# Two transformer blocks on eight cores: all convolution products on GpSimd, and two plainer orders on TensorE

## The diff under test

GpSimd makes the tap products of all eight feature tiles, and VectorE only sums. The down product goes through the banks in the order 0 to 7 in every slot but the last (whose order stays), and waits for the last reads of the gate and up tiles before its first product. The four query rows are turned one after the other, ahead of the value products. The first block keeps its order.

```diff
--- before.py
+++ after.py
@@ -53,9 +53,6 @@
 
 TAPS = 31
 SWA_PAIRS = 8
-DOWN_ORDER = (2, 3, 6, 7, 0, 1, 4, 5)
-TAPS_ON_DVE = (3, 5, 7)
-TAPS_ON_POOL = [f for f in range(8) if f not in TAPS_ON_DVE]
 KV_HEADS = 2
 PAIRS_PER_KV = SWA_PAIRS // KV_HEADS
 PH = 8
@@ -395,11 +392,6 @@
 
             return ps[:, 1 if j else 0, :]
 
-        def tap_products(f):
-            windows = u[:, f, HALO - TAPS + 1:HALO - TAPS + 1 + OWN]
-            windows = bass.AP(windows.tensor, windows.offset, [list(windows.ap[0]), [1, OWN], [1, TAPS]])
-            return taps[:, f % 2, :, :], windows, v("conv2", f * TAPS, TAPS).unsqueeze(1).to_broadcast([P, OWN, TAPS])
-
         def tile(name, i):
             return TILE[name, i]
 
@@ -502,13 +494,15 @@
                 pool.tensor_tensor(u[:, f, :], u[:, f, :], glu_g[:, f % 4, :], ALU.mult).then_inc(sem("u_gated"), 1)
                 pool.wait_ge(sem("u_gated"), f + 1)
                 pool.tensor_tensor(u[:, f, 0:HALO], u[:, f, 0:HALO], v("halo", 0, HALO), ALU.mult).then_inc(sem("u"), 1)
-                if f in TAPS_ON_DVE:
-                    continue
                 pool.wait_ge(sem("u"), f + 1)
                 if f >= 2:
 
                     pool.wait_ge(sem("conv"), f - 1)
-                pool.tensor_tensor(*tap_products(f), ALU.mult).then_inc(sem("taps"), 1)
+                windows = u[:, f, HALO - TAPS + 1:HALO - TAPS + 1 + OWN]
+                windows = bass.AP(windows.tensor, windows.offset, [list(windows.ap[0]), [1, OWN], [1, TAPS]])
+                pool.tensor_tensor(taps[:, f % 2, :, :], windows,
+                                   v("conv2", f * TAPS, TAPS).unsqueeze(1).to_broadcast([P, OWN, TAPS]), ALU.mult
+                                   ).then_inc(sem("taps"), 1)
 
             pool.wait_ge(sem("mean_done"), 4)
             pool.memset(weighed[:, :, :], 0.0).then_inc(sem("zeroed"), 1)
@@ -1310,17 +1304,16 @@
                     window_mean(0)
                 split_tiles(g + 1, "fu", s, normed_parts)
 
+            pe.wait_ge(*tile_read("fg", FF_TILES - 1))
+            pe.wait_ge(*tile_read("fu", FF_TILES - 1))
             g0 = SLOT_OF["down"]
             for s in range(FF_TILES // 2):
                 slot_ready(g0 + s)
 
                 pe.wait_ge(sem("hid_low"), 2 * s + 2)
                 final = s == FF_TILES // 2 - 1
-                order = [(j, c) for c in range(KD) for j in range(2)] if final else [(j, c) for j in range(2) for c in DOWN_ORDER]
-                for n, (j, c) in enumerate(order):
-                    if s == 0 and n == DOWN_ORDER.index(0):
-                        pe.wait_ge(*tile_read("fg", FF_TILES - 1))
-                        pe.wait_ge(*tile_read("fu", FF_TILES - 1))
+                order = [(j, c) for c in range(KD) for j in range(2)] if final else [(j, c) for j in range(2) for c in range(KD)]
+                for j, c in order:
                     last = split_products(ps[:, c, :], g0 + s, j * D + c * P, hids[:, 2 * s + j, :, :], s == 0 and j == 0,
                                           final and j == 1)
                     if final and j == 1:
@@ -1395,7 +1388,7 @@
                 pe.wait_ge(sem("hw"), k + 1)
                 last = mm(bank("kv", 0)[:, 0:WIN], weights(g, k, 0), normed(k), start=(k == 0), stop=(k == KD - 1))
             last.then_inc(sem("tiles_done"), 1)
-            for s in range(2):
+            for s in range(4):
                 turn_rows("q2", s)
             for b in range(2):
                 w = min(P, WIN - b * P)
@@ -1405,8 +1398,6 @@
                               stop=(k == KD - 1))
                 last.then_inc(sem("tiles_done"), 1)
                 if b == 0:
-                    for s in (2, 3):
-                        turn_rows("q2", s)
                     pe.wait_ge(*tile_read("kv", 0))
                     mm(ps[:, PV, 0:WIN], perm, k2[:, :], start=True, stop=True).then_inc(sem("swapped"), 1)
             pe.wait_ge(sem("turned_out"), 4)
@@ -1903,16 +1894,8 @@
                 square_added(1, k)
             window_normed(2, "norm1")
 
-            def products_here(f):
-                dve.wait_ge(sem("u"), f + 1)
-                dve.wait_ge(sem("conv"), f - 1)
-                dve.tensor_tensor(*tap_products(f), ALU.mult).then_inc(sem("taps_here"), 1)
-
             def conv_sum(f):
-                if f in TAPS_ON_DVE:
-                    dve.wait_ge(sem("taps_here"), TAPS_ON_DVE.index(f) + 1)
-                else:
-                    dve.wait_ge(sem("taps"), TAPS_ON_POOL.index(f) + 1)
+                dve.wait_ge(sem("taps"), f + 1)
                 dve.tensor_reduce(conv[:, f, :], taps[:, f % 2, :, :], AX_X, ALU.add).then_inc(sem("conv"), 1)
 
             dve.wait_ge(sem("csin"), 1)
@@ -1942,13 +1925,9 @@
             conv_sum(1)
             dve.wait_ge(sem("sw_by_act"), 1 + SWA_PAIRS)
             dve.reciprocal(swst[:, 2, :], swst[:, 1, :]).then_inc(sem("sw_by_dve"), 1)
-            conv_sum(2)
-            for f in (3, 5):
-                products_here(f)
+            for f in range(2, 6):
                 conv_sum(f)
-                if f == 3:
-                    conv_sum(4)
-            products_here(7)
+
             conv_sum(6)
             conv_sum(7)
```

## The program it belongs to

```python
def swiglu(x, w_gate, w_up, w_down):
    return (jax.nn.silu(x @ w_gate) * (x @ w_up)) @ w_down

def conformer_conv(val, gate, conv_w, conv_b, ln_g, ln_b, w_conv_out):
    u = val * jax.nn.sigmoid(gate)
    up = jnp.pad(u, ((0, 0), (CONV_WIDTH_2 - 1, 0), (0, 0)))
    y = lax.conv_general_dilated(
        up, conv_w[:, None, :], window_strides=(1,), padding="VALID",
        dimension_numbers=("NWC", "WIO", "NWC"), feature_group_count=CONV_CH_2) + conv_b
    y = jax.nn.silu(layernorm(y, ln_g, ln_b))
    return y @ w_conv_out

def peer(h, w_pq, sub_keys, u_emb, v_emb):
    q = (h @ w_pq).reshape(B, S, PEER_HEADS, 2, PEER_DHALF)
...
    gate = jax.nn.softmax(best, axis=-1).astype(h.dtype)
...
        a = jax.nn.gelu(jnp.einsum("ced,cd->ce", u_emb[idx], hx), approximate=False)
        return jnp.einsum("ce,ced->cd", g * a, v_emb[idx])
```

## The kernel as it stood

| what | value |
|---|---|
| median of 3 runs | 672.8 us (672.46 to 673.23) |
| the profiled execution, its own time | 673.53 us |
| its span on the slowest core | 671.4 us (all cores: 660.7 to 671.4) |
| PE, DVE, ACT, POOL busy | 588.5, 398.1, 231.9, 146.4 us |
| the chain that ended last | PE 70%, DMA 16%, DVE 7% |
| a pair of matmuls of the down product, start to start | 0.29 us |
| the first gather is issued at | 457.6 us |
| convolution products (GpSimd, VectorE), sums (VectorE) | 4.15 us, 2.2 us; 2.2 us |

### Profiler output for the unedited kernel

How to read it: one execution, slowest core, us unless ns; L and a number is a source line. 1 busy time by engine, 2 the same in 40 slices (tenths; PEclk the granted TensorE clock), 3 DMA queues, 4 the chain that set the end, 5 groups by cost and what they waited for, 6 DMA issues and landing times.

```text
span 671.4 us, 10132 instructions; the slowest of 8 cores (660.7 to 671.4 us)
## 1 busy us (share of the span) xinstructions
PE 588.5 (88%) x4066; PEld 455.9 (68%) x4066; DVE 398.1 (59%) x750; ACT 231.9 (35%) x470; POOL 146.4 (22%) x144
## 2 busy tenths in 40 slices
PE   2999999999999999999999999994895997555664
PEld 1898899766999999999999989883621222111111
DVE  3747362463469999986443764247776664545444
ACT  4632452245554555534343726131211100000001
POOL 0000000000204444530013750014241442323200
PEclk9999999999999999999999998887675887999787
DMA  8931131233566666966899989995999999999994
GB/s 248 337 134 64 63 126 63 70 119 103 207 233 218 245 218 225 305 246 235 288 327 344 346 291 328 342 326 158 321 342 339 343 342 322 334 344 339 341 337 160
DMA packets 24399, 169.05 MB, mean 252 GB/s; under 512 B 2848, under 2 KB 2976, under 8 KB 4384
## 3 DMA queue, kind: packets, MB, share of 16 engines
q1 hardware_dynamic: 14848, 101.28, 44.2%
q0 software_dynamic: 9360, 67.11, 29.6%
q10 hardware_dynamic: 144, 0.01, 0.0%
HBM read 168.12 MB, written 0.26 MB: 251 GB/s over the span
## 4 chain that ended last, share of the span: by engine, by line
PE 70%; DMA 16%; DVE 7%; issue 2%; ACT 1%; another core or an unknown queue 1%; POOL 1%; SPq 0%; DVEq 0%; POOLq 0%
DMA gath<-in_experts,idx 15%; PE ps L1009 14%; PE ps L1355 9%; PE ps L997 7%; PE ps L1010 6%; PE ps L1069 5%; PE ps L1568 5%; PE ps L1038 5%; PE ps L1253 3%; PE ps L1557 3%; PE ps L1204 2%; DMA xT<-in_x 2%; PE ps L1269 1%; PE ps L1109 1%
## 5 line engine op out<-in xcount | busy, mean ns | idle before, releaser
L1568 PE MATMUL ps<-gath,weighed 128*64 128x512 f32 x256 | 83.0, 732 | 51.5 <-DVE weighed L2127 51.5
L2119 DVE CUSTOM_DVE_ANT_0 product<-gath,ps 128x1024 f32<-128x1024 f32 x64 | 78.2, 1221 | 58.6 <-DMA gath<-in_experts,idx 47.0
L1609 DVE TENSOR_TENSOR parts<-ring,parts 128x2048 fp32r<-128x2048 f32 x38 | 87.3, 2300 | 24.8 <-ACT parts L561 24.7
L1009 PE MATMUL ps<-hws,parts 128*128 128x384 f32 x352 | 101.3, 361 | 0.0
L1010 PE MATMUL ps<-hws,parts 128*128 128x192 f32 x352 | 88.4, 251 | 0.0
L528 POOL DMA_INDIRECT gath<-in_experts,idx x63 | 59.8, 950 | 123.1 <-PE ps L1568 98.0
L561 ACT ACTIVATE parts<-ring 128x2048 fp32r<-128x2048 f32 x38 | 72.4, 1908 | 31.7 <-PE ps L1010 19.4
L1568 PEld LDWEIGHTS ps<-gath,weighed 128*64 128x64 f32 x256 | 14.2, 152 | 81.5 <-DVE weighed L2127 78.7
L948 ACT ACTIVATE gelus<-dots 128x1 f32<-128x1 f32 x64 | 13.0, 203 | 160.3 <-DVE dots L2119 160.3
L1010 PEld LDWEIGHTS ps<-hws,parts 128*128 128x128 f32 x352 | 67.3, 191 | 0.0
L1009 PEld LDWEIGHTS ps<-hws,parts 128*128 128x128 f32 x352 | 66.1, 188 | 0.0
(11 more groups left out here) (285 smaller groups left out, 963.6 us busy)
## 6 DMA issues: line engine op xcount, KB each, us to landing
ring<-in_w_slots SPq DMA_DIRECT2D x83, 1024.0 KB, 7.5
extra<-in_w_slots SPq DMA_DIRECT2D x7, 1024.0 KB, 15.3
xT<-in_x SPq DMA_DIRECT2D x2, 512.0 KB, 10.5
xT<-in_x SPq DMA_DIRECT2D x1, 1024.0 KB, 13.1
bias<-in_rel_tiles SPq DMA_DIRECT2D x1, 1024.0 KB, 22.4
skT<-in_sub_keys SPq DMA_DIRECT2D x1, 1024.0 KB, 10.7
gath<-in_experts,idx POOLq DMA_INDIRECT x63, 25.7
cst<-in_cst SPq DMA_DIRECT2D x1, 512.0 KB, 18.8
```

Of the source, the lines that this page charges most:

```text
L1009: mm(to[:, 0:2 * WIN], high, x.rearrange("p a n -> p (a n)"), start=start, stop=False, skip_group_check=True)
L1568: last = mm(ps[OWN * half:OWN * half + OWN, 0, :], weighed[:, g % QUADS, :], gath[:, GATHER_BUFFERS[g % GATHERS], at:at + 512], start=Fals ...
L1609: dve.tensor_tensor(parts[:, BUFFER[g], :], ring[:, BUFFER[g], :], parts[:, HIGH[g], :].bitcast(F32), ALU.subtract).then_inc(sem("w_low"), 1)
L2119: dve.tensor_tensor_reduce(product[:, :], gath[:, b, 0:D], ps[:, SCORES + 2 * (g % 2):SCORES + 2 * (g % 2) + 2, :].rearrange("p a n -> p ( ...
```

## Timing with the edit

Change in run time: +0.50%.

The changed kernel takes 675.99 us (median of 4 runs, 675.66 to 677.29) against 673.01 us before. The ratio is 1.0050, 95% interval 1.0037 to 1.0062: 2.5 to 4.2 us slower. In some executions the cores of one die run some per cent slower whatever the program, and the medians and ratios here leave these executions out.

The account below looks back on a forecast made before the run. TensorE, busy nearly without a break from 290 to 407 us, sets the time, with full DMA engines behind it; +1.1, +1.4 and +1.5 us add up to +4.0 us: 676.6 us, range 673.8 to 679.2.

Parts of the forecast that it names:

- The convolution: End of the convolution: GpSimd's six products in a row from 375.82 end near 404.3; +1.5 us, nothing to hide it.
- The four turns in a row: Query rows: fourth turn can't start before about 353.6, value products started at 352.12; less 0.2 us, +1.4 us.
- The down product in bank order: Start of the down product: four product pairs of 0.29 us come later, after VectorE's last up tile read; +1.1 us.
- Nothing is given back: Gather stream, DMA engines at 1.00: delays before the first gather come out at the end, +4.0 us in all.
- The other side: Clock kept at 1.00 from 400 us to first routing by pauses: some 7 us back, about 670 us; faster 0.08.

## Review

### Why the prediction was right, and where a step of it missed

The prediction was a slowdown of 4.0 us to 676.6 us, as the sum of three new waits of TensorE, all passed on to the end. (4.0 us on top of 672.8 is 676.8, so the stated time is 0.2 us short of its own sum.) Measured were 675.99 us, with an interval of +2.5 to +4.2 us, and +3.7 us by the stretches of the trace. The main cause is what was forecast: TensorE sets the time from the feed-forward part to the first gather, the change makes it wait in three places, +0.6, +1.5 and +1.5 us, and behind them nothing has slack.

- **The convolution** was put at +1.5 us: GpSimd needs 4.15 us and 0.7 us of gating for each of six tiles in a row, and ends later than the old split. From the first convolution tile to the layer mean, the stretch grew from 49.20 to 50.74 us, and with this part alone the kernel was 1.4 us slower (0.8 to 2.0). The forecast end of GpSimd's last product, 404.3 us, also came: it ended at 406.4 us, which is 404.3 once the 2.1 us by which the two earlier parts delay it are taken off. Right in mechanism and size. VectorE's three products of 2.2 us, taken away, brought nothing, since it then waited 2.6 to 2.8 us for each product of GpSimd. The parts of the 1.5 us are not equal: with the product of feature tile 3 alone moved to GpSimd the stretch was already 1.0 us longer, because a product that VectorE still had then held up a gating step of GpSimd for longer (2.37 us, where the kernel before took 1.34 and an undisturbed one 0.39). With a second product moved it was 1.6 us longer, and the third added nothing.
- **The four turns in a row** were put at +1.4 us: the third and fourth must wait until ScalarE has copied the first two out of PSUM. TensorE waited 1.06 us before the third turn, the stretch from the query rows to the first convolution tile grew by 1.55 us, and with this part alone the kernel was 1.8 us slower (1.1 to 2.6). The mechanism is right. The terms as stated, a fourth turn at 353.6 us against value products at 352.12, less 0.2 us, give only 1.3 us; the fourth turn's own time ahead of the value products is not in them.
- **The down product in bank order** was put at +1.1 us, and this step missed: it is 0.6 us. The four pairs of products that used to run during VectorE's last read do come later, by 1.1 us. What the prediction left out is a wait at the fourth weight slot of the down product, where TensorE used to overtake VectorE's splitting of the weights and lost 0.5 us. With the later start that wait is gone. With this part alone the second block begins 0.6 us later and the kernel is 0.7 us slower (0.1 to 1.3).
- **Nothing is given back** behind the three waits. On six of the eight cores the time from the layer mean to the first gather is unchanged (on two it is 1.3 us longer), and the DMA engines are at 0.98 to 1.00 while the gathers run. With 4.1 us more of GpSimd work ahead of the layer mean the kernel was 9.4 us slower than before (8.4 to 10.4), not less than the sum: 3.7 + 4.1 us, and 1.4 us more for a clock that fell to 0.50 behind the longer pause. From the first gather to the end of its span the median core takes 212.4 us before and 212.5 us after.
- **The other side**, a clock that stays at 1.00 thanks to the pauses and gives 7 us back, did not come. In the changed kernel all eight cores fell to 0.81 between 399 and 402 us, though TensorE had paused for 1.5 us near 290 us and for 1.1 us near 353 us. In the kernel before, with neither pause, two of the eight cores did stay at 1.00. They took 44.1 us from the layer mean to the routing instead of 49.8, so a clock that stays is worth 5.7 us and not 7, and no pause is needed for it. What decides it stays open.

The parts alone sum to 1.4 + 1.8 + 0.7 = 3.9 us, the stretches to 3.7 us, and the interval of the changed kernel, +2.5 to +4.2 us, holds both. By their traces the parts alone even sum to 4.2 us at the layer mean. Most of the 0.5 us between can be accounted for: with the turns alone or the down product alone, TensorE itself on most cores sets the end of the stretch to the layer mean and, being later, spends more of it at 0.81, which makes the stretch 49.36 and 49.52 us instead of 49.20; in the changed kernel TensorE waits 1.1 to 1.7 us for GpSimd there, and this stays hidden. Whether the difference between the 3.7 us of the stretches and the +3.0 us of the medians (+3.4 by the ratio) is anything but scatter stays open; from first to last gather issue alone the cores differ by more than that (170 to 174 us).

### What to carry to other kernels

On an engine that sets the time, look at what it does while another engine still empties a buffer: products in free banks, or other products between two turns, cost nothing where they stand and come out in full when they are put behind the wait. Before a delay is counted in full, look further down the same engine for a wait on a third engine that keeps its own schedule: it takes up part of it, here 0.5 of 1.1 us. When elementwise work is shared between VectorE and GpSimd, count the end of the slower chain and not the sum, and check which short GpSimd steps fall beside long two-input operations of VectorE.

### What the runs showed of the hardware

A GpSimd multiplication of 128x96 took 0.39 us by itself, 1.34 us when it began halfway through a two-input operation of VectorE, and 2.37 us when it began at its start; it ended just after VectorE's. A multiplication of 128x32, 0.24 us otherwise, took 2.11 us beside another such product in the kernel before (core 4):

```profile
382.14 2.22 DVE L1909 TENSOR_TENSOR taps<-u,vec 128x1984 f32<-128x1984 f32 x1
...
382.35 2.11 POOL L504 TENSOR_TENSOR u<-u,vec 128x32 f32<-128x32 f32 x1
```

Beside VectorE's reductions, which read one input, GpSimd's products of 128x1984 kept their 4.1 to 4.2 us.

None of the pauses ahead of the first gather raised TensorE's clock. With GpSimd's last product made twice TensorE paused for 5.2 us ahead of the layer mean, with the clock at 0.81 before it, and was then granted 0.50 (1.2 GHz) in the stretch from 414.0 to 419.5 us; by the clock records the other seven cores fell to 0.50 there too. In the changed kernel two of the eight cores met the same after a pause of 1.5 us, while on the six others, with pauses of 1.1 to 1.7 us, the clock stayed, so the length of the pause alone does not decide it there. The stretches of core 4, and of core 5 where the clock stayed (busy us of PE, PEld, DVE, ACT, POOL; clock, DMA share, GB/s):

```profile
410.00:413.00 3.00, 3.00 (x32) 3.00 (x30) 1.72 (x3) 0.96 (x2) 0.00 (x0) 0.50 0.98 314
```

```profile
410.00:413.00 3.00, 2.81 (x40) 2.77 (x42) 2.26 (x4) 0.68 (x2) 0.00 (x0) 0.81 1.04 330
```

It cost those two cores 1.3 us from the layer mean to the mean of the next norm (35.75 us instead of 34.44). They had been 1.0 to 1.3 us ahead of the latest cores, so the latest first gather moved by 0.3 us at most (461.5 instead of 461.2 us).

Cores of one die need not share a clock: in the kernel before, cores 0 and 1 fell to 0.81 near 398 us while cores 2 and 3 stayed at 1.00 until 450.9 and 447.9 us.
